# Expert gathers of two heads alternated, routing placed between dot products, and convolution sums kept in PSUM

**Profile.** The page is one execution under the profiler, slowest core; times in us unless marked ns, Lnnn a source line. Parts: engine busy times, 40 slices in busy tenths (PEclk is TensorE's granted clock), DMA queues, the critical chain, the costliest instruction groups (busy, mean ns, idle before and its releaser), DMA issues.

```text
span 3538.7 us, 29790 instructions
## 1 busy us (share of the span) xinstructions
PE 2574.7 (73%) x9143; PEld 1492.4 (42%) x9147; DVE 1945.8 (55%) x2824; ACT 631.7 (18%) x1171; POOL 1600.5 (45%) x1262
## 2 busy tenths in 40 slices
PE   8999667766677666666993897666767776767665
PEld 8988423323333222222792677222333333333332
DVE  6153655555555555555399506555555555555554
ACT  4434200000001000011341443001101010000000
POOL 7876733333345333333582386433333353333332
PEclk9999888888888888888996799888888888888888
DMA  7644899999999999999862265999999999999998
GB/s 234 184 166 144 325 403 401 404 393 395 397 402 388 406 407 397 405 407 395 293 184 66 72 202 175 401 399 416 404 395 402 415 388 403 402 394 406 399 392 340
DMA packets 249461, 1203.31 MB, mean 340 GB/s; under 512 B 24389, under 2 KB 108725, under 8 KB 117686
## 3 DMA queue, kind: packets, MB, share of 16 engines
q0 software_dynamic: 147456, 1073.81, 75.5%
q1 hardware_dynamic: 101942, 128.66, 11.5%
HBM read 1200.29 MB, written 2.10 MB: 340 GB/s over the span
## 4 chain that ended last, share of the span: by engine, by line
PE 41%; DMA 30%; issue 14%; DVE 8%; POOL 4%; ACT 1%; DVEq 1%; POOLq 0%; ACTq 0%; SPq 0%
DMA proj<-in_peer_u,expert_u 29%; PE ps L658 28%; PE ps L455 4%; PE ps L456 4%; PE ps L457 4%; DVE proj L1174 3%; POOL proj L402 3%; DVE proj L1051 1%; POOL w_low L381 1%; PE ps L449 1%; DVE proj L1010 1%; DVE proj L1007 0%; ACT scratch L865 0%; PE ps L605 0%; DVEq L1051 0%
## 5 line engine op out<-in xcount | busy, mean ns | idle before, releaser
L658 PE MATMUL ps<-vring,scratch 128*128 128x512 f32 x4032 | 1812.9, 613 | 822.6 <-ACT scratch L865 802.0
L658 PEld LDWEIGHTS ps<-vring,scratch 128*128 128x128 f32 x4032 | 791.4, 197 | 1844.0 <-issue 1641.1
L1174 DVE CUSTOM_DVE_ANT_0 proj<-proj,ps 128x2048 f32<-128x2048 f32 x448 | 1024.5, 2287 | 815.3 <-DMA proj<-in_peer_u,expert_u 812.6
L402 POOL DMA_INDIRECT proj<-in_peer_u,expert_u x512 | 536.4, 1048 | 811.1 <-DVE dots L1174 751.4
L411 POOL DMA_INDIRECT vring<-in_peer_v,expert_v x512 | 501.9, 980 | 834.1 <-PE ps L658 753.8
L381 POOL TENSOR_TENSOR w_low<-raw,w_high 128x1024 fp32r<-128x1024 f32 x224 | 557.9, 2494 | 268.7 <-ACT w_high L709 267.7
L860 ACT ACTIVATE gelu<-dots 128x16 f32<-128x16 f32 x32 | 6.9, 216 | 1978.4 <-DVE dots L1174 1978.4
L455 PE MATMUL ps<-zT_high,w_high 128*128 128x256 f32 x1152 | 335.0, 291 | 17.3 <-POOL w_low L381 17.3
L457 PE MATMUL ps<-zT_high,w_low 128*128 128x256 f32 x1152 | 331.2, 288 | 0.0
L456 PE MATMUL ps<-zT_low,w_high 128*128 128x256 f32 x1152 | 331.1, 287 | 0.0
L709 ACT ACTIVATE w_high<-raw 128x1024 fp32r<-128x1024 f32 x224 | 237.8, 1063 | 373.5 <-PE ps L457 373.5
(11 more groups left out here) (160 smaller groups left out, 1287.7 us busy)
## 6 DMA issues: line engine op xcount, KB each, us to landing
raw<-in_ev_w_in SPq DMA_DIRECT2D x64, 512.0 KB, 3.7
raw<-in_od_w_in SPq DMA_DIRECT2D x64, 512.0 KB, 3.7
raw<-in_ev_w_out SPq DMA_DIRECT2D x32, 512.0 KB, 4.2
raw<-in_peer_w_q SPq DMA_DIRECT2D x32, 512.0 KB, 4.4
raw<-in_od_w_out SPq DMA_DIRECT2D x32, 512.0 KB, 4.1
proj<-in_peer_u,expert_u POOLq DMA_INDIRECT x512, 7.8
vring<-in_peer_v,expert_v POOLq DMA_INDIRECT x512, 10.6
h<-in_x SPq DMA_DIRECT2D x2, 1024.0 KB, 5.9
```

The source lines that it names most:

```text
L402: g.indirect_dma_start(out=uslot[j % USLOTS], out_offset=None, in_=peer_u.rearrange("l e d -> (l e) d"), in_offset=bass.IndirectOffsetOnAx ...
L658: last = mm(ps[:, 4 * b + q, :], diag[:, j, :], vslot[j % VSLOTS][:, q * BANK:(q + 1) * BANK], start=False, stop=False)
L1174: v.tensor_tensor_reduce(out=slot, in0=slot, in1=tokens, scale=1.0, scalar=0.0, op0=ALU.mult, op1=ALU.add, accum_out=dots[:, j:j + 1]).the ...
```

**Starting point.**

| What | Value |
|---|---|
| Time, median of 3 runs (lowest to highest) | 3535.47 us (3528.76 to 3537.31) |
| Profiled execution: its own time; its span | 3540.44 us; 3538.7 us |
| Busy: TensorE, VectorE, ScalarE, GpSimd | 2574.7, 1945.8, 631.7, 1600.5 us |
| Indirect DMA: bytes, share of 16 DMA engines | 1073.81 MB, 75.5% |
| DMA share and rate from 600 to 1000 us, 2300 to 3000 us | 0.99 at 398 GB/s, 0.99 at 402 GB/s |
| Weights (the product of gelu and gates) of head 8 to those of head 16, layer 0 | from 1003.87 to 1674.82 us: 83.9 us a head |
| V gathers that wait for TensorE to free a slot, clock 1.00: issued at | 1011.66, 1015.09 and 1018.52 us: 3.43 us a V row |
| TensorE busy from 1880 to 1960 us (layer 1's mixer) | 11.16 of 80 us |

**Reference program.**

```python
def peer_ffn(xn, w_q, subkeys, u_tab, v_tab):
    ...
    scores = jnp.einsum('thpk,hpnk->thpn', q.astype(jnp.float32), subkeys.astype(jnp.float32))
    s_top, i_top = lax.top_k(scores, PEER_TOPK)
    cand_s = s_top[:, :, 0, :, None] + s_top[:, :, 1, None, :]
    cand_i = i_top[:, :, 0, :, None] * PEER_NKEYS + i_top[:, :, 1, None, :]
    f_s, f_pos = lax.top_k(cand_s.reshape(t, PEER_HEADS, kk), PEER_TOPK)
    e_idx = jnp.take_along_axis(cand_i.reshape(t, PEER_HEADS, kk), f_pos, axis=-1)
    gates = jax.nn.softmax(f_s, axis=-1).astype(xn.dtype)
    ...
        uc = jnp.take(u_tab, ic, axis=0)
        act = gc * jax.nn.gelu(jnp.einsum('cd,ced->ce', xc, uc), approximate=False)
        vc = jnp.take(v_tab, ic, axis=0)
        return jnp.einsum('ce,ced->cd', act, vc)
...
def conformer_conv(a, g, conv_w, conv_b, gn_g, gn_b):
    z = a * jax.nn.sigmoid(g)
    z = causal_dwconv(z, conv_w) + conv_b          # 31 taps, per channel
    (group norm, then silu)
...
    h = x
    for layer in range(DEPTH):        # 2 layers
        z = rms_norm(h, mix_norm_g[layer])
        (layer 0: pooling + short convolution; layer 1: spatial gating + conformer_conv; each
         between one input and one output projection)
        h = h + mix
        h = h + peer_ffn(rms_norm(h, ffn_norm_g[layer]), ...)
    return rms_norm(h, final_norm_g)
```

**Modification.**

- Gathers: after a lead of 12 U gathers, GpSimd issues one V gather and one U gather in turn; from U gather 16 on, the U gathers are those of the next head.
- Routing of the head after is cut in 11 parts, one behind each of the first 11 dot products of this head; the two lists of experts become one of two halves, used in turn.
- ScalarE's order follows; it makes the diagonal matrices in fours as TensorE frees them.
- VectorE adds eight V rows of a layer's last head, where it was four.
- The convolution's running sums go to PSUM banks 4 to 7 in place of SBUF (the last step of each writes to SBUF); ScalarE's wait for the convolution is dropped, and TensorE waits once for all of it.

```diff
-DVE_ROWS = (9, 11, 13, 15)
+DVE_ROWS = (1, 3, 5, 7, 9, 11, 13, 15)
+LAG = 12
...
-            def gather_u(L, b, i, j):
-                listed = [(experts_u, i + ((L * BLOCKS + b) * HEADS + 2))] if j == 0 else []
-                before = L * SLOTS_FREED_U + b * HEADS * TOPK
-                wait_unfused(pool, *listed, (u_free, i * TOPK + (before + j + 1)))
+            def gather_u(L, i, hd, j):
+                if j == 0:
+                    wait_unfused(pool, (listed, i * 2 + (L * BLOCKS * HEADS + hd + 2)))
+                wait_unfused(pool, (u_free, i * (2 * TOPK) + (L * SLOTS_FREED_U + hd * TOPK + j + 1)))
                 g.indirect_dma_start(
                     out=uslot[j % USLOTS], out_offset=None, in_=peer_u.rearrange("l e d -> (l e) d"),
-                    in_offset=bass.IndirectOffsetOnAxis(ap=expert_u[:, j:j + 1], axis=0),
+                    in_offset=bass.IndirectOffsetOnAxis(ap=experts[:, hd % 2, j:j + 1], axis=0),
                 ).then_inc(u_in[j % USLOTS], 16)
 
-            def gather_v(L, b, i, j):
-                listed = [(experts_v, i + ((L * BLOCKS + b) * HEADS + 1))] if j == 0 else []
-                before = L * SLOTS_FREED_V + b * HEADS * TOPK
-                wait_unfused(pool, *listed, (v_free, i * TOPK + (before + j + 1)))
+            def gather_v(L, i, hd, j):
+                before = L * SLOTS_FREED_V + hd * TOPK
+                if hd == BLOCKS * HEADS - 1 and j >= VSLOTS:
+                    if j - VSLOTS in DVE_ROWS:
+                        pool.wait_ge(v_summed, L * len(DVE_ROWS) + DVE_ROWS.index(j - VSLOTS) + 1)
+                    else:
+                        by_pe = len([r for r in range(j - VSLOTS + 1) if r not in DVE_ROWS])
+                        pool.wait_ge(v_free, before + VSLOTS + by_pe)
+                else:
+                    wait_unfused(pool, (v_free, i * (2 * TOPK) + (before + j + 1)))
                 g.indirect_dma_start(
                     out=vslot[j % VSLOTS], out_offset=None, in_=peer_v.rearrange("l e d -> (l e) d"),
-                    in_offset=bass.IndirectOffsetOnAxis(ap=expert_v[:, j:j + 1], axis=0),
+                    in_offset=bass.IndirectOffsetOnAxis(ap=experts[:, hd % 2, j:j + 1], axis=0),
                 ).then_inc(v_in[j % VSLOTS], 16)
 
-            def experts(L):
-                for j in range(TOPK):
+            def gathers(L):
+                last = BLOCKS * HEADS - 1
+                for j in range(LAG):
                     if j < RAW:
                         low_half(j, (L + 1) * PARTS - RAW + j)
                     gather_u(L, 0, 0, j)
-                for j in range(TOPK):
+                for j in range(LAG, TOPK):
+                    gather_v(L, 0, 0, j - LAG)
+                    gather_u(L, 0, 0, j)
+                for j in range(TOPK - LAG, VSLOTS):
                     gather_v(L, 0, 0, j)
-                for b in range(BLOCKS):
-                    with pool.Fori(1 - b, HEADS) as i:
-                        for j in range(TOPK):
-                            gather_u(L, b, i, j)
-                        for j in range(TOPK):
-                            gather_v(L, b, i, j)
+                for j in range(VSLOTS - TOPK + LAG):
+                    gather_u(L, 0, 1, j)
+                for j in range(VSLOTS, TOPK):
+                    gather_v(L, 0, 0, j)
+                    gather_u(L, 0, 1, j - TOPK + LAG)
+                def head(i, hd):
+                    for j in range(TOPK):
+                        gather_v(L, i, hd, j)
+                        if j + LAG < TOPK:
+                            gather_u(L, i, hd, j + LAG)
+                        elif hd < last:
+                            gather_u(L, i, hd + 1, j + LAG - TOPK)
+                with pool.Fori(0, HEADS - 1) as i:
+                    head(i, 1)
+                    head(i, 2)
+                head(0, last)
 
             low_halves(0)
-            experts(0)
+            gathers(0)
             low_halves(1)
-            experts(1)
+            gathers(1)
...
+                            pe.wait_ge(conv_summed, CH // 2)
                             for c2 in range(CH // 2):
-                                pe.wait_ge(conv_summed, c2 + 1)
...
-                            act.wait_ge(conv_summed, CH // 2)
...
+                last = BLOCKS * HEADS - 1
+                next_scores(0, 1)
+                weighting(0, 0)
+                exponentials(0, H0 + 1)
+                next_scores(0, 2)
+                with act.Fori(0, HEADS - 1) as i:
+                    exponentials(i, H0 + 2)
+                    next_scores(i, 3)
+                    weighting(i, 1)
+                exponentials(0, H0 + HEADS + 1)
+                next_scores(0, HEADS + 2)
+                block_out(0)
+                weighting(0, HEADS)
+                with act.Fori(0, HEADS - 3) as i:
+                    exponentials(i, H0 + HEADS + 2)
+                    next_scores(i, HEADS + 3)
+                    weighting(i, HEADS + 1)
+                exponentials(0, H0 + last)
+                weighting(0, last - 1)
+                weighting(0, last)
...
-                        sums = [(proj[:, odd * 2 * CH + c, :], odd, c) for odd in range(2) for c in (2 * t, 2 * t + 1)]
+                        halves = [ps[:, 4 + 2 * (t % 2) + odd, :].rearrange("p (c t) -> p c t", c=2)
+                                  for odd in range(2)]
+                        sums = [(halves[odd][:, c % 2, :], odd, c) for odd in range(2) for c in (2 * t, 2 * t + 1)]
+                        if t == 0:
+                            dve.wait_ge(keys_ready, 4)
+                            dve.wait_ge(sgu_copied, 2)
...
-                            v.scalar_tensor_tensor(sum_, padded[:, c, TAPS - 1:TAPS - 1 + SEQ],
+                            v.scalar_tensor_tensor(proj[:, c, :], padded[:, c, TAPS - 1:TAPS - 1 + SEQ],
                                                    convT[:, (TAPS - 1) * CH + c:(TAPS - 1) * CH + c + 1], sum_,
                                                    ALU.mult, ALU.add).then_inc(conv_step, 1)
                         dve.wait_ge(conv_step, before + TAPS * 2)
-                        v.tensor_tensor(proj[:, cs, :], proj[:, cs, :], proj[:, 2 * CH + 2 * t:2 * CH + 2 * t + 2, :],
-                                        ALU.add).then_inc(conv_summed, 1)
+                        v.tensor_tensor(proj[:, cs, :], proj[:, cs, :], halves[1], ALU.add).then_inc(conv_summed, 1)
...
-                        for j in range(TOPK):
-                            slot = uslot[j % USLOTS]
-                            per = TOPK // USLOTS
-                            dve.wait_ge(u_in[j % USLOTS],
-                                        i * (16 * per) + 16 * (heads * per + j // USLOTS + 1))
-                            v.tensor_tensor_reduce(out=slot, in0=slot, in1=tokens, scale=1.0, scalar=0.0,
-                                                   op0=ALU.mult, op1=ALU.add,
-                                                   accum_out=dots[:, j:j + 1]).then_inc(u_free, 1)
-                            if j == TOPK // 2 - 1:
-                                dve.wait_ge(exp_done, i + (heads + 1))
-                                routed(v.reciprocal(denom[:, 1:2], denom[:, 0:1]))
-                                v.tensor_scalar(gates[:, :], expo[:, :], denom[:, 1:2], None, ALU.mult)\
-                                    .then_inc(route_step, 1)
-                                n[0] += 1
-                                dve.wait_ge(v_free, i * TOPK + (L * SLOTS_FREED_V + VSLOTS + b * HEADS * TOPK))
-                                v.scalar_tensor_tensor(expert_v[:, :], key[:, 0, :], float(NKEYS), key[:, 1, :],
-                                                       ALU.mult, ALU.add).then_inc(experts_v, 1)
-                        assert n[0] == ROUTE_STEPS, n
-                        dve.wait_ge(gelu_done, i + (heads + 1))
-                        dve.wait_ge(route_step, i * ROUTE_STEPS + (heads + 1) * ROUTE_STEPS)
-                        v.tensor_tensor(weight[:, :], gelu[:, :], gates[:, :], ALU.mult).then_inc(weights_done, 1)
...
+                def list_experts(i, hd):
+                    if hd > 1:
+                        wait_unfused(dve, (v_in[VSLOTS - 1], i * 64 + 32 * (H0 + hd - 1)))
+                    v.scalar_tensor_tensor(experts[:, hd % 2, :], key[:, 0, :], float(NKEYS), key[:, 1, :],
+                                           ALU.mult, ALU.add).then_inc(listed, 1)
...
+                def one_head(i, hd, tokens):
+                    for j in range(TOPK):
+                        slot = uslot[j % USLOTS]
+                        per = TOPK // USLOTS
+                        dve.wait_ge(u_in[j % USLOTS],
+                                    i * (32 * per) + 16 * ((H0 + hd) * per + j // USLOTS + 1))
+                        v.tensor_tensor_reduce(out=slot, in0=slot, in1=tokens, scale=1.0, scalar=0.0,
```

(160 more changed lines are left out.)

**Estimate beforehand.** The prediction took DMA engines to bound the expert stages and the convolution beside GpSimd to delay layer 1's mixer. 3535 - 105 - 68 gave near 3362 us; it predicted 3365 us, 8 times in 10 between 3325 and 3430 us.

**After the run.** Faster: a run takes 4.9% less time than it did.

| | Before | After |
|---|---|---|
| Time, median (lowest to highest) | 3535.59 us (3528.76 to 3537.31) | 3362.6 us (3361.18 to 3364.16) |
| Ratio, 95% interval | | 0.9514, 0.9498 to 0.9531 |
| Span of the profiled execution | 3538.7 us | 3362.0 us |
| Layer 0's expert stage ends (VectorE's first reciprocal of the next norm) | 1721.78 us | 1672.03 us |
| Layer 1's mixer ends (the same mark) | 2120.59 us | 1997.74 us |

The kernel is 173 us faster. From the marks, of the 176.7 us between the two traces 49.8 came from layer 0's expert stage, 73.1 from layer 1's mixer (398.8 us to 325.7 us) and 53.9 from layer 1's expert stage (1409.7 us to 1355.8 us).

What follows compares the result with a forecast made beforehand.

Steps and rivals of the forecast that it cites:

- The rate: Expert stages: DMA rate rises to about 418 GB/s, a head takes 80.3 us, 3.6 us less, 115 us over 32 heads.
- The 10 us given back for head 1 and the turn between blocks: Expert stages: 10 us taken back from 115 us for head 1's unhidden routing in each layer and the turn between blocks.
- 105 us forecast: Expert stages of both layers: the saving after 10 us is taken back from 115 us.
- The routing: Expert stages: the change was to hide the routing, except head 1's in each layer; no separate size given.
- The convolution: Layer 1's mixer: with sums in PSUM four groups take 25 to 30 us each, ending near 1870 us; 68 us saved.
- The 0.42 us of a step that reads PSUM: Layer 1's mixer: a like step reading PSUM took 0.42 us beside GpSimd's work, 1.66 us for four.
- The feared clock: Expert stages: granted clock falls to 0.50 and stays, TensorE at 109 us a head, kernel near 4270 us; slower given 0.06.

Runs made afterwards that it cites:

- the same base: The kernel before with only the convolution part of the change (running sums in PSUM, ScalarE's wait for the convolution dropped): 3444.55 us, ratio 0.976.

**Why the prediction was right.**

**The main cause.** Two gains, on separate parts of the path. In the expert stages the DMA engines went from about 400 to 422 GB/s, because the ring of four U slots no longer limits how many gathers are under way: 83.8 us a head became 79.9 us, 103.6 us over the two stages. With the dots halved and nothing else changed in the kernel before, a head took 79.89 us, which shows that the slot ring, paced by VectorE's dot, was what held the rate down. In layer 1's mixer, convolution sums in PSUM took 73.1 us off, since TensorE had stood idle for 69 us waiting for the convolution; with that part alone the mixer shrank by 72.8 us.

**How the ring set the pace.** In a stretch with only U gathers a slot's cycle was 7.8 us from issue to landing, 2.29 us for the dot and some six tenths between: about 10.7 us for four slots, and the gathers of such a stretch were in fact issued 2.68 us apart in the mean, against 2.48 us that the DMA engines need. With the dots halved they were issued 2.51 us apart. A second, smaller dip, to 332 GB/s from 1034 to 1040 us in the kernel before, comes at the end of a stretch of V gathers, which wait there for TensorE at 3.43 us a row; its share was not measured by itself. In turn with V gathers a U slot has 4 x 4.97 us, two gathers to each step. The transfers then queue until landing takes 16.7 us, and the engines never run dry: their share is 1.01 from 600 to 1000 us, so that nothing more is to be had from the order. The Trainium skill, in "HBM Reference", section "Specifications (TRN2)", gives about 425 GB/s for a core that streams alone; the 422 GB/s here agree.

**The rate, forecast at 418 GB/s and 80.3 us a head.** Right in kind, a little low: it reached 422 GB/s, 79.5 us in most heads, 79.9 us in the mean. From the first head's weights to the last's it gave 54.2 us in layer 0 and 52.3 us in layer 1, head 1's wait included.

**The 10 us given back for head 1 and the turn between blocks.** Too small for what it named. Heads 1 (counted from 0) came 87.4 and 88.0 us behind heads 0, GpSimd waiting 19.08 us for the list, and the four heads at the turn between blocks took 80.2 to 80.8 us in layer 0: together some 24 us over 79.5 us a head in the two layers, where 10 us were taken back. Two terms are missing from the prediction. Heads 0 had their weights 14 and 10 us later than before, since four V gathers now go ahead of head 0's last U gather; with the gathers alone put back in blocks of 16, 11.6 and 11.0 us of that were gone. And the tails from the last weights to the end of the stage shrank from 47.0 and 47.6 us to 37.4 and 35.9 us. With the gathers alone back in blocks they were 43.5 and 42.2 us: so 6.2 and 6.4 us of it came from the order of the gathers, by which the V rows of a head lag less behind it, and the rest from what else was changed, of which the eight V rows on VectorE are the likely part (not tried by themselves). The errors nearly cancel: 106.4 - 24.1 + 21.3 us, or 103.6 us measured for the expert stages, against 105 us forecast. That the sum came so near was luck; its terms were not that good.

**The routing, which the prediction took as hidden by the change.** This reason failed. It was hidden before, under the V gathers: there GpSimd waited for a list only twice, 8.0 us in all. Between the dots it is a condition and not a gain: with the old order of gathers it cost 6.1 us a head (89.85 against 83.75 us), since it lengthens a slot's cycle where that is the limit; and with the alternating order but the routing left behind the weights a head took 97.6 us, since the list of the next head comes too late. How finely it is cut matters little: with all parts in one piece behind the eleventh dot a head took 0.65 us more.

**The convolution, forecast at 68 us and 25 to 30 us for a group of channels.** Right, and a little better: 56 steps took 22.03 us beside GpSimd's subtractions where they had taken 87.03 us, a group took 26 us from start to start, TensorE's idle 69 us of 80 were gone and 73.1 us came off. In the kernel before, an equal operation with two SBUF inputs took 2.29 and 1.85 us beside GpSimd and 0.69 us without it, TensorE being busy in both.

One of its readings was wrong without harm. The 0.42 us of a step that reads PSUM were taken from four steps at 1729.19 us, as measured beside GpSimd's work, but GpSimd stood idle just then, from 1727.67 to 1730.91 us. GpSimd's timeline and the next four such steps of VectorE in the kernel before:

```profile
1725.32 2.35 POOL L381 TENSOR_TENSOR w_low<-raw,w_high 128x1024 fp32r<-128x1024 f32 x1 [18.74 <-ACT w_high L709]
1730.91 9.62 POOL L381 TENSOR_TENSOR w_low<-raw,w_high 128x1024 fp32r<-128x1024 f32 x4 [3.24 <-ACT w_high L709]
```

```profile
1731.60 1.66 DVE L956 SCALAR_TENSOR_TENSOR zT_low<-ps,colA,zT_high 128x256 fp32r<-128x256 f32 x4 [0.74 <-ACT zT_high L698]
```

These did run beside GpSimd's subtractions, and took 1.66 us as well.

**The feared clock.** The way to a slower kernel was that V rows come to TensorE every 5.2 us (by the forecast of 80.3 us a head it is 5.0 us), and the granted clock falls to 0.50 and stays. TensorE in fact stays in bursts, as V rows gather in eight slots until the weights come; its clock was 0.84 from 600 to 1000 us before and 0.85 after. Where rows did come one by one, in the kernel with the routing behind the weights, it was busy 3.8 to 4.7 of each 6 us from 1042 to 1084 us at a granted clock of 1.00, with one short fall ahead of that (0.76 in the mean from 1030 to 1036 us). A clock that falls and stays did not show in either form.

**What to carry to other kernels.**

When DMA looks nearly busy throughout, compare its rate in stretches, not in the mean: 400 GB/s was 416 to 423 in most windows with V gathers under way and 310 to 410 with U gathers. Count the slots of the slower stretch: issue to landing as measured there, plus the consumer's time, divided by the slots, has to stay under the transfer time of one (here 10.7 us by four, against 2.48 us). Two streams with their own rings, issued in turn, give each slot twice the time, but only if the addresses of both are there early; check what makes the address list before changing the order. And where a chain of float32 operations on VectorE with two inputs in SBUF runs beside GpSimd work, its running sum is better put in PSUM: 56 steps took 22.03 us in place of 87.03 us.

**What the runs showed that was not expected.**

- Two changes that each make a kernel slower (+176 us and +420 us from the same base) together made it faster by 82 us. Had they been tried one at a time, both would have been thrown away.
- Gathers beside dots that read both inputs from SBUF (heads 0 and 8, counted from 0) can be slower to issue. In the kernel before, GpSimd's issue took 2.13 to 2.63 us in ten U gathers of head 8 in layer 0, where the dots with tokens in PSUM left it at 0.94 us, and that head took 86.3 us. In the kernel after three gathers in that head took 1.3 to 2.83 us, and it cost nothing that shows, since seven gathers were under way.
- With the routing behind the weights, TensorE worked in turns of 3.67 us and pauses of about 1.3 us, and its granted clock was 1.00 from 1042 to 1084 us. Behind a pause of 1.98 us, up to 1032.64 us, it was 0.50 from 1034 to 1036 us all the same. In the kernel after it fell to 0.50 in the wait of 18.57 us.
